# Moving a 16-byte step from the copies of an expert unit's result to the weight loads of its scatter

## Chip, cores and metric

The kernel runs on one core of a Trainium2 chip. The metric is the device time of one execution in microseconds (us), as the median of several runs.

## The reference, cut to what matters

Two groups of 128 tokens (a prompt and a sample, model width D = 1024) pass through the same two layers. Each layer has a modulated norm, four parallel mixers, an output projection, and then a mixture of experts: 64 experts, of which each token takes 6, and one shared expert. The part that matters here:

```python
gate = sum(one_hot(idx, 64) * wts)                       # 256 tokens x 64 experts
hid = silu(einsum('btd,edf->btef', h, w_gate)) * einsum('btd,edf->btef', h, w_up) * gate[..., None]
routed = einsum('btef,efd->btd', hid, w_down)            # w_gate, w_up: 64 x 1024 x 256; w_down: 64 x 256 x 1024
x = x + g2 * (routed + shared)
```

## The kernel before

**Units.** In each layer the experts are ordered by load and cut into 22 units (`WORK`) of 128 slots each: units 0, 1 hold two experts with 64 slots each, units 2, 3 one expert with 128, units 4 to 10 two experts with 64, units 11 to 21 four experts with 32. A slot is one token that goes to one expert.

**Weights.** The weights of one expert come from HBM as three ring slots of 1 MB (128 partitions x 2048 fp32), each by two transfers of 512 KB: two slots with a half of gate and up each ("h0" and "h1"), and one with the down matrix. The ring has 8 slots. SyncE issues the transfers in a fixed order (L482), and before each it waits until TensorE has released the slot that lies 8 back (`unit_used`). So TensorE sets when a transfer may start, and the transfers set when TensorE may go on.

**One unit on TensorE,** in program order: gate and up of the unit's slots (L1145; h0, then h1), half of a gather that fetches the tokens of a later unit (L1077), the *scatter of the unit before* (`scatter()`, L1084), four transposes (L630), the other half of the gather (L1077), and the down product (L1174). The last two units have no gather.

**The result.** The down product leaves 128 slots x 1024 columns in banks 6 and 7 of PSUM, in the order of D. ScalarE scales it by the slot's gate and rounds it to fp32r as `y_hi` (L1422). VectorE then makes the remainder `y_lo` (L1804). The scatter adds both to the sum of the layer, which lies in banks 0 to 3 with D on the partitions: for each of 8 blocks of 128 columns and for both parts one matmul of 128 x 128 weights (the block of `y_hi` or `y_lo`) by 256 columns of `slotT` (which token a slot belongs to), 16 in all. There are 23 scatters in a layer: one in each unit (that of unit 0 adds zeros) and one behind the last unit.

**The blocks.** Block b of the sum holds not 128 neighbouring columns of D but every fourth of one half: column `h*512 + 4*p + c` lies on partition p of block `b = 4*h + c`. Before, the two copies turn their output into that order (`by_block`), so that the weights of the scatter are 128 neighbouring columns. Elsewhere in the same kernel weights are taken from the ring with that step of 4 fp32 values: in the output projection (L979) and in the down product of the shared expert (L1100).

Of the kernel before, what the change touches and what calls it, by code (L numbers as in the profile page):

```python
# [20 lines left out]
F32 = mybir.dt.float32  # L21
I32 = mybir.dt.int32
ALU = mybir.AluOpType
ACT = mybir.ActivationFunctionType
AX_X = mybir.AxisListType.X

P = 128
# [4 lines left out]
BH, BL = 2, 4  # L32
HROWS = P * BL
# [3 lines left out]
TT = NG * T  # L37
# [161 lines left out]
def build(nc, a, out):  # L199

    ctx = ExitStack()
    with ctx:
# [47 lines left out]
        gslot = sb("gslot", [P, 1])  # L250
# [85 lines left out]
        slotT = sb("slotT", [P, TT], F32R)  # L336
# [3 lines left out]
        y_hi = sb("y_hi", [P, D], F32R)  # L340
        y_lo = sb("y_lo", [P, D], F32R)
# [12 lines left out]
        ps = ctx.enter_context(nc.psum_tensor("ps", [P, 8, 512], F32))  # L354
        B = lambda i: ps[:, i, :]


        by_block = lambda y: y[:].rearrange("s (b q) -> s q b", b=BL)
        y_rows = ps[:, 6:8, :].rearrange("s h n -> s (h n)").rearrange("s (q b) -> s q b", b=BL)
        y_at = lambda b: ((b % BL) * BH + b // BL) * P  # L360


        by_pair = lambda x: x.rearrange("s (f p) -> s p f", f=2)
# [7 lines left out]
        S = {}  # L371
# [254 lines left out]
        def _(pe):  # L626
            mm = nc.tensor.matmul
# [24 lines left out]
            for l in range(DEPTH):  # L652
# [48 lines left out]
                for j in range(3):  # L701
                    c = tr(ps[0:(P if j < 2 else NOPE + ROPE), 1, j * P:(j + 1) * P],
                           kcache[:, j, 0:(P if j < 2 else NOPE + ROPE)])
# [40 lines left out]
                for j in range(N_IN):  # L744
                    w = in_unit(j)
                    if j == 1:
# [3 lines left out]
                        for b in range(KB):  # L750
                            m = mm(ps[NOPE:NOPE + ROPE, bank, TT:2 * TT], w[:, b, KVL:KVL + ROPE], hT[:, b, :],
                                   start=(b == 0), stop=(b == KB - 1))
                    elif j in (5, 7):
                        m = token_major(j, w)
                    elif j == 8:

                        bank = into(8)
                        for h in range(SH):
                            r, c = h // 2, h % 2
                            for b in range(KB):  # L760
                                m = mm(ps[64 * r:64 * r + 64, bank, c * TT:(c + 1) * TT], w[:, b, h * SD:(h + 1) * SD],  # L761
                                       hT[:, b, :], start=(b == 0), stop=(b == KB - 1))
                    elif j == 9:
# [3 lines left out]
                        m = token_major(10, w)  # L767
                    else:
                        m = feature_major(j, lambda h, b, w=w: w[:, b, h * P:(h + 1) * P])
# [13 lines left out]
                for g in range(NG):  # L783
                    for cb in range(2):
                        m = mm(ps[:, 6 + g, cb * 256:(cb + 1) * 256], u2(U_FN)[:, g, cb * P:(cb + 1) * P], C["dft"],
                               start=True, stop=True)
# [8 lines left out]
                for h in range(MH):  # L795
                    for b in range(2):
                        m = mm(ps[0:HQ, h // 2, (h % 2) * TT:(h % 2 + 1) * TT], wq[:, b, h * HQ:(h + 1) * HQ], cqn[:, b, :],
                               start=(b == 0), stop=(b == 1))
# [6 lines left out]
                for n in range(3):  # L805
                    m = mm(ps[:, 2 + n // 2, (n % 2) * 256:(n % 2 + 1) * 256], ckvT[:, n, :], wkv[:, :, NOPE:],
                           start=True, stop=True)
# [6 lines left out]
                for cb in range(2):  # L814
                    for h, m_ in enumerate(("fcos", "fsin")):
                        m = mm(ps[:, 6, cb * TT:(cb + 1) * TT], C[m_], F1[:, cb, h].rearrange("p g t -> p (g t)"),
                               start=(h == 0), stop=(h == 1))
# [5 lines left out]
                for h, bank in enumerate((4, 5, 0, 1)):  # L823
                    m = mm(ps[0:NOPE, bank, 0:3 * T], wkv[:, h, 0:NOPE], ckvT[:].rearrange("p n t -> p (n t)"),
                           start=True, stop=True)
# [3 lines left out]
                for ob in range(2):  # L829
                    for cb in range(2):  # L830
                        m = mm(ps[:, 7, ob * TT:(ob + 1) * TT], fnw[:, cb, ob * P:(ob + 1) * P], F2[:, cb, :],
                               start=(cb == 0), stop=(cb == 1))
# [45 lines left out]
                for h in range(SH):  # L878
                    r, c = h // 2, h % 2
                    q = u2(U_SQ)[64 * r:64 * r + 64, c, :]  # L880
# [3 lines left out]
                    m = score(ps[:, 2 + r, c * TT + T:(c + 1) * TT], q[:, T:TT], kcT[64 * r:64 * r + 64, :])  # L884
# [20 lines left out]
                for h in range(MH):  # L905
                    r, c = h // 2, h % 2
                    score(ps[:, 4 + r, c * T:(c + 1) * T], qT[:, h, 0:T], kT[:, h, 0, :])
                    m = score(ps[:, 2 + r, c * TT:(c + 1) * TT], qT[:, h, T:TT], kT[:, h, 1:3, :].rearrange("p n t -> p (n t)"))
# [29 lines left out]
                for n in range(4):  # L938
                    m = tr(ps[:, 2, n * P:(n + 1) * P], KD[:, n, :])
# [3 lines left out]
                for n in range(4):  # L943
                    for r in range(2):
                        h = 2 * (n % 2) + r
                        m = mm(ps[64 * r:64 * r + 64, 3, n * HD:(n + 1) * HD], KDt[:, n, 64 * r:64 * r + 64],
                               Vh[:, n // 2, 0, h * HD:(h + 1) * HD], start=True, stop=True)
# [12 lines left out]
                for d in range(2):  # L960
                    for q in range(HP):
                        for g in range(NG):
                            n = (d * HP + q) * NG + g
                            for r in range(2):
                                h = 2 * q + r
                                o = ps[64 * r:64 * r + 64, 2 * d + r, (q * NG + g) * T:(q * NG + g + 1) * T]
                                if g == 1:
                                    mm(o, s0[64 * r:64 * r + 64, d, q, :], QD[64 * r:64 * r + 64, d * HP + q, :],
                                       start=True, stop=False)
                                m = mm(o, Vh[:, d, g, h * HD:(h + 1) * HD], AT[:, r * 8 + n, :],  # L970
                                       start=(g == 0), stop=True)
# [22 lines left out]
                for k in range(N_OUT - 1):  # L994
                    unit_full(pe, l, U_OUT + k)
                    for j in range(N_OUT):
                        m = project(k, j)
# [4 lines left out]
                for j in range(N_OUT):  # L1002
                    m = project(N_OUT - 1, j)
# [15 lines left out]
                for g in range(NG):  # L1019
                    for b in range(KB):  # L1020
                        wait(pe, "h_ready" if g == 0 else "h_ready_lat", l, KB + b + 1)
                        m = mm(ps[:, 6, g * NE:(g + 1) * NE], hT[:, b, g * T:(g + 1) * T], wr[:, b, :],
                               start=(b == 0), stop=(b == KB - 1))
# [3 lines left out]
                for g in range(NG):  # L1027
                    for b in range(KB):
                        m = tr(ps[:, 2 * g + b // 4, (b % 4) * P:(b % 4 + 1) * P], hT[:, b, g * T:(g + 1) * T])
                m.then_inc(S["h_turned"][0], 1)  # L1030

                for i in range(2):
# [4 lines left out]
                    for h in range(2):  # L1037
                        for b in range(KB):
                            m = mm(ps[:, 4 + i, h * TT:(h + 1) * TT], w[:, b, h * P:(h + 1) * P], hT[:, b, :],  # L1039
                                   start=(b == 0), stop=(b == KB - 1))  # L1040
                    used(m)
                    if i == 0:
# [7 lines left out]
                        for g in range(NG):  # L1050
                            o = ps[:, 7, g * NE:(g + 1) * NE]
                            m = mm(o, C["before"], sel[:, g, :], start=True, stop=(g == 0))
                            if g == 1:
                                m = mm(o, C["ones"], sel[:, 0, :], start=False, stop=True)
# [3 lines left out]
                for g in range(NG):  # L1058
                    m = tr(ps[:, 6, g * P:(g + 1) * P], rg[:, g].rearrange("t k e -> t (k e)"))
# [20 lines left out]
                def scatter():  # L1080

                    for b in range(KB):
                        for part in (y_hi, y_lo):
                            m = mm(ps[:, b // 2, (b % 2) * TT:(b % 2 + 1) * TT], part[:, y_at(b):y_at(b) + P], slotT[:],  # L1084
                                   start=False, stop=False, skip_group_check=True)
                    m.then_inc(S["scattered"][0], 1)

# [114 lines left out]
        def _(act):  # L1202
            fn = nc.scalar.activation
# [17 lines left out]
            for l in range(DEPTH):  # L1221
# [185 lines left out]
                for u in range(NU):  # L1407
                    n = WORK[u][1]
                    unit_done(act, l, unit_of(u, "in", 1, n - 1))
                    fn(silu_g[:, 0:256], ps[:, 5, 0:256], ACT.Silu).then_inc(S["silu_done"][0], 1)  # L1410
                    wait(act, "turned", l, u + 1)
                    fn(hidT[:].rearrange("p f t -> p (f t)"), ps[:, 5, 0:256], ACT.Copy).then_inc(S["hidT_copied"][0], 1)

                    if u // 2 + 1 < NBUF:
                        wait(act, "gathered", l, 4 + 2 * u + 2)
                        i = 2 * (u % 2) + 1
                        fn(hslots[:, 1 - (u // 2) % 2, 2 * i:2 * i + 2, :].rearrange("p b n -> p (b n)"), B(4), ACT.Copy)\
                            .then_inc(S["gather_copied"][0], 1)

                    unit_done(act, l, unit_of(u, "down", 0, n - 1))  # L1420
                    wait(act, "slotT_ready", l, u + 2)
                    fn(by_block(y_hi), y_rows, ACT.Copy, scale=gslot[:, 0:1])\  # L1422
                        .then_inc(S["yhi_done"][0], 1)
                wait(act, "over_listed", l, 1)
                over_visits(act, l, visit)
# [14 lines left out]
        def _(dve):  # L1440
# [52 lines left out]
            for l in range(DEPTH):  # L1493
# [288 lines left out]
                for u in range(NU):  # L1782
                    buf = (u // 2) % 2
                    wait(dve, "silu_done", l, u + 1)
                    v.tensor_tensor(by_pair(hid[:, 0:256]), of_pair(ps[:, 5, 256:512]), of_pair(silu_g[:, 0:256]), ALU.mult)\  # L1785
                        .then_inc(S["hid_ready"][0], 1)

                    if u // 2 + 1 < NBUF:
                        copy_fill(1 - buf, 2 * (u % 2), 4 + 2 * u + 1)

                    wait(dve, "turned", l, u + 1)

                    if u // 2 + 1 < NBUF:
                        wait(dve, "gather_copied", l, 4 + 2 * u + 2)
                    else:
                        wait(dve, "hidT_copied", l, u + 1)
                    v.tensor_scalar(slotT[:], ps[:, 5, 256:512], 0.0, None, ALU.is_gt)
                    v.tensor_reduce(gslot[:], ps[:, 5, 256:512], AX_X, ALU.max).then_inc(S["slotT_ready"][0], 1)
                    if u % 2 == 1 and u + 3 < NU:
                        places(u + 3)  # L1800
                        places(u + 4) if u + 4 < NU else None

                    wait(dve, "yhi_done", l, u + 1)
                    v.scalar_tensor_tensor(by_block(y_lo), y_rows, gslot[:, 0:1],  # L1804
                                           by_block(y_hi).bitcast(F32), ALU.mult, ALU.subtract).then_inc(S["y_ready"][0], 1)
                over_visits(dve, l, visit)
                wait(dve, "sums_done", l, 1)
                for j in range(KB // 2):
# [44 lines left out]
```

## Time and profile before

| what | value |
|---|---|
| median of 3 runs | 1691.3 us (1685.61 to 1691.63) |
| the profiled execution, its own time | 1691.84 us |
| its span, first to last instruction | 1689.7 us |
| TensorE matmul busy | 1317.2 us, 78% of the span |
| TensorE weight load busy (overlaps the matmul) | 780.7 us, 46% |
| VectorE busy, ScalarE busy | 378.8 us (22%), 296.5 us (18%) |
| bytes moved, mean rate | 496.54 MB, 294 GB/s |
| mean granted TensorE clock | 0.873 |

The share of an engine is a mean over stages with different limits. The experts of the first layer run from 356.5 to 868 us of the span, those of the second from 1149 to 1663 us. A "unit" in what follows is one of the 22 of `WORK`.

### The profile page before, as it was taken

Reading aid. Unit: us, or ns where it says so; the run is one execution under the profiler, and the core shown is the slowest. Engines: PE = TensorE matmul, PEld = TensorE weight load, DVE = VectorE, ACT = ScalarE, POOL = GpSimd, SP = SyncE. Lnnn points to the kernel's source line nnn. Section 1 sums busy time; section 2 is a strip of 40 time slices with the busy share of each in tenths; the row PEclk is TensorE's granted clock in tenths of the full one; section 3 lists DMA queues with packets and bytes.
Section 4 is the critical chain, followed back from the end, with each engine's and each line's share of the span. In section 5 each row is a group of like instructions: output and inputs, shape, how many; then the busy total and the mean of one; then the engine's idle time right before and its main releaser. Section 6 shows DMA issues by size and latency. Waiting matters only on the chain.

```text
span 1689.7 us, 19581 instructions
## 1 busy us (share of the span) xinstructions
PE 1317.2 (78%) x7713; PEld 780.7 (46%) x7713; DVE 378.8 (22%) x708; ACT 296.5 (18%) x465; POOL 42.1 (2%) x77
## 2 busy tenths in 40 slices
PE   5899999889997656555559979989999656566564
PEld 2775557855553223222137757875555223222222
DVE  1103300533332111111030051252233101111103
ACT  1123311202221001101011251121222101101002
POOL 2000000110000000000000000000000000000000
PEclk9899899899998788788779975879999787788877
DMA  9736687268999999999983300217799999999990
GB/s 347 237 125 230 247 314 289 81 239 305 392 408 406 400 395 392 402 407 406 404 291 112 113 31 3 80 70 282 293 397 409 397 404 392 407 406 409 405 390 35
DMA packets 152685, 496.54 MB, mean 294 GB/s; under 512 B 16126, under 2 KB 36714, under 8 KB 152464
## 3 DMA queue, kind: packets, MB, share of 16 engines
q1 hardware_dynamic: 150064, 490.39, 75.5%
q0 software_dynamic: 2528, 4.88, 1.0%
q8 instruction: 63, 1.03, 0.2%
q14 instruction: 30, 0.25, 0.0%
HBM read 493.46 MB, written 1.74 MB: 293 GB/s over the span
## 4 chain that ended last, share of the span: by engine, by line
PE 61%; DMA 25%; SPq 7%; DVE 3%; ACT 2%; issue 2%; POOL 0%; DVEq 0%; POOLq 0%
PE ps L1145 16%; DMA ring<-in_moe_w_up 16%; DMA ring<-in_moe_w_down 8%; PE ps L1174 7%; SPq L482 7%; PE ps L685 4%; PE ps L733 4%; PE ps L979 4%; PE ps L1077 3%; PE ps L1084 3%; PE ps L916 3%; PE ps L740 2%; PE ps L630 2%; PE ps L1039 2%; PE ps L761 2%
## 5 line engine op out<-in xcount | busy, mean ns | idle before, releaser
L1145 PE MATMUL ps<-ring,hslots 128*32 128x512 f32 (+2 forms) x2048 | 398.4, 772 | 243.4 <-DMA ring<-in_moe_w_up 242.7
L1145 PEld LDWEIGHTS ps<-ring,hslots 128*32 128x32 f32 (+2 forms) x2048 | 115.8, 147 | 520.5 <-issue 519.4
L1174 PE MATMUL ps<-ring,hidT 128*32 128x512 f32 (+2 forms) x1024 | 163.6, 610 | 25.2 <-DMA ring<-in_moe_w_down 25.2
L1785 DVE TENSOR_TENSOR hid<-ps,silu_g 128x256 f32<-128x256 f32 x44 | 27.6, 626 | 487.3 <-ACT silu_g L1410 487.3
L1804 DVE SCALAR_TENSOR_TENSOR y_lo<-ps,gslot,y_hi 128x1024 fp32r<-128x1024 f32 x44 | 87.3, 1985 | 187.9 <-ACT y_hi L1422 187.9
L1410 ACT ACTIVATE silu_g<-ps 128x256 f32<-128x256 f32 x44 | 16.9, 384 | 588.8 <-PE ps L1145 588.8
L1422 ACT ACTIVATE y_hi<-ps,gslot 128x1024 fp32r<-128x1024 f32 x44 | 88.9, 2021 | 163.9 <-PE ps L1174 163.9
L1077 PE MATMUL ps<-sel,h_hi 128*128 128x256 f32 x352 | 96.9, 309 | 6.6 <-DVE selw L1742 4.5
L1174 PEld LDWEIGHTS ps<-ring,hidT 128*32 128x32 f32 (+2 forms) x1024 | 50.3, 121 | 106.8 <-issue 99.7
L1084 PE MATMUL ps<-slotT,y_hi 128*128 128x256 f32 x368 | 91.6, 286 | 8.3 <-DVE y_lo L1804 8.3
L685 PE MATMUL ps<-ring,scond 128*32 128x256 f32 x768 | 89.5, 633 | 2.9 <-DMA ring<-in_w_ada 2.9
L1084 PE MATMUL ps<-slotT,y_lo 128*128 128x256 f32 x368 | 91.3, 285 | 0.0
L1077 PE MATMUL ps<-sel,h_lo 128*128 128x256 f32 x352 | 86.8, 280 | 0.0
L733 PE MATMUL ps<-HX,ring 128*128 128x256 f32 x320 | 74.8, 396 | 14.9 <-ACT krT L1225 14.9
L1077 PEld LDWEIGHTS ps<-sel,h_hi 128*128 128x128 f32 x352 | 66.3, 188 | 39.3 <-issue 31.3
L1084 PEld LDWEIGHTS ps<-slotT,y_hi 128*128 128x128 f32 x368 | 70.8, 192 | 13.9 <-DVE y_lo L1804 10.1
L733 PEld LDWEIGHTS ps<-HX,ring 128*128 128x128 f32 x320 | 63.6, 200 | 25.5 <-issue 16.2
L1084 PEld LDWEIGHTS ps<-slotT,y_lo 128*128 128x128 f32 x368 | 71.0, 193 | 0.0
L1077 PEld LDWEIGHTS ps<-sel,h_lo 128*128 128x128 f32 x352 | 66.4, 189 | 1.1 <-issue 1.0
L979 PEld LDWEIGHTS ps<-OT,ring 128*128 128x128 f32 x256 | 60.6, 329 | 2.4 <-issue 1.9
L979 PE MATMUL ps<-OT,ring 128*128 128x256 f32 x256 | 61.4, 403 | 0.0
L685 PEld LDWEIGHTS ps<-ring,scond 128*32 128x32 f32 x768 | 27.4, 127 | 60.2 <-issue 52.0
(327 smaller groups left out, 1225.0 us busy)
## 6 DMA issues: line engine op xcount, KB each, us to landing
ring<-in_moe_w_gate SPq DMA_DIRECT2D x256, 512.0 KB, 7.8
ring<-in_moe_w_up SPq DMA_DIRECT2D x256, 512.0 KB, 9.5
ring<-in_moe_w_down SPq DMA_DIRECT2D x256, 512.0 KB, 8.7
ring<-in_w_ada SPq DMA_DIRECT2D x96, 512.0 KB, 8.1
ring<-in_w_in SPq DMA_DIRECT2D x36, 512.0 KB, 7.9
ring<-in_w_out SPq DMA_DIRECT2D x16, 512.0 KB, 4.1
ring<-in_sh_w_gate SPq DMA_DIRECT2D x4, 512.0 KB, 5.3
ring<-in_sh_w_up SPq DMA_DIRECT2D x4, 512.0 KB, 5.5
```

The costliest lines, as they stand in the source:

```text
L482: sp.dma_start(dst, src).then_inc(s, 16)
L630: return nc.tensor.transpose(o, i, ident[0:n, 0:n])
L685: m = mm(o, scond[:, b, :], cols[:, 2 * (c % 2):2 * (c % 2) + 2], start=(b == 0), stop=(b == KB - 1))
L733: m = mm(ps[:, bank, h * TT:(h + 1) * TT], lhs(h, b), hT[:, b, :], start=(b == 0), stop=(b == KB - 1))
L916: m = mm(ps[0:w, 6 - 2 * r + n // 4, (n % 4) * T + j * CK:(n % 4) * T + (j + 1) * CK], Kt[64 * r:64 * r + 64, j, n, 0:w], Qt[64 * r:64 * r ...
L979: m = mm(ps[:, OUT_BANK[j], h * TT:(h + 1) * TT], block(w[:, i], 2 * j + h), OT[:, OUT_ORDER[2 * k + i], :], start=(k == 0 and h == 0 and ...
L1077: m = mm(o, part[:, g, b * P:(b + 1) * P], sel01[:, buf, g, :], start=(n == 0), stop=(n == 3))
L1084: m = mm(ps[:, b // 2, (b % 2) * TT:(b % 2 + 1) * TT], part[:, y_at(b):y_at(b) + P], slotT[:], start=False, stop=False, skip_group_check=True)
L1145: m = mm(ps[s * e:s * e + s, 5, :], hslots[:, buf, 4 * h + b, at + s * e:at + s * e + s], w[:, :, b, :], start=(h == 0 and b == 0), stop=( ...
L1174: m = mm(ps[s * e:s * e + s, 6 + c, :], hidT[:, f, s * e:s * e + s], w[:, f, c * 512:(c + 1) * 512], start=(f == 0), stop=(f == 1))
L1422: fn(by_block(y_hi), y_rows, ACT.Copy, scale=gslot[:, 0:1])\
L1804: v.scalar_tensor_tensor(by_block(y_lo), y_rows, gslot[:, 0:1], by_block(y_hi).bitcast(F32), ALU.mult, ALU.subtract).then_inc(S["y_ready"] ...
```

## The change

`y_hi` and `y_lo` keep the order that the result has in PSUM: both copies read and write 1024 neighbouring columns. The scatter picks the block out of them instead: its weights are 128 columns with a step of 4 fp32r values, 16 bytes. Nothing else differs: the same number of instructions on each engine, in the same order, with the same waits.

```diff
-        by_block = lambda y: y[:].rearrange("s (b q) -> s q b", b=BL)
-        y_rows = ps[:, 6:8, :].rearrange("s h n -> s (h n)").rearrange("s (q b) -> s q b", b=BL)
-        y_at = lambda b: ((b % BL) * BH + b // BL) * P
+        y_block = lambda y, b: y[:, (b // BL) * HROWS:(b // BL + 1) * HROWS].rearrange("s (p c) -> s c p", c=BL)[:, b % BL]
+        y_rows = ps[:, 6:8, :].rearrange("s h n -> s (h n)")
...
-                            m = mm(ps[:, b // 2, (b % 2) * TT:(b % 2 + 1) * TT], part[:, y_at(b):y_at(b) + P], slotT[:],
+                            m = mm(ps[:, b // 2, (b % 2) * TT:(b % 2 + 1) * TT], y_block(part, b), slotT[:],
                                    start=False, stop=False, skip_group_check=True)
...
-                    fn(by_block(y_hi), y_rows, ACT.Copy, scale=gslot[:, 0:1])\
+                    fn(y_hi[:], y_rows, ACT.Copy, scale=gslot[:, 0:1])\
                         .then_inc(S["yhi_done"][0], 1)
...
-                    v.scalar_tensor_tensor(by_block(y_lo), y_rows, gslot[:, 0:1],
-                                           by_block(y_hi).bitcast(F32), ALU.mult, ALU.subtract).then_inc(S["y_ready"][0], 1)
+                    v.scalar_tensor_tensor(y_lo[:], y_rows, gslot[:, 0:1],
+                                           y_hi[:].bitcast(F32), ALU.mult, ALU.subtract).then_inc(S["y_ready"][0], 1)
```

## Rows read from the trace of the kernel before

**Rows 1.** Chain in order of time, unit 0, 356 to 372: start, us, what.

```profile
356.54 7.09 PE ps L1145 x32
...
364.76 1.91 PE ps L1084 x16
...
371.63 6.87 PE ps L1145 x32
```

**Rows 2.** Windows, projection, units 3 and 6: length, engines busy, clock, DMA share, GB/s.

```profile
272.00:302.00 30.00, 30.00 (x132) 30.00 (x129) 5.19 (x15) 0.60 (x1) 0.00 (x0) 1.00 0.59 226
...
401.25:415.80 14.55, 14.55 (x63) 8.53 (x63) 5.48 (x9) 3.41 (x4) 0.00 (x0) 1.00 0.63 217
445.70:460.60 14.90, 14.90 (x86) 7.66 (x84) 4.10 (x5) 3.42 (x4) 0.00 (x0) 1.00 1.03 409
```

**Rows 3.** TensorE's waits, 520 to 868: us in total, times, longest.

```profile
PE ps L1145 <- DMA ring<-in_moe_w_up: 121.1, 22, 6.7
PE ps L1174 <- DMA ring<-in_moe_w_down: 13.7, 10, 2.7
PE ps L1084 <- DVE y_lo L1804: 4.2, 1, 4.2
```

**Rows 4.** Instruction groups, shapes apart: count, busy us, mean ns, idle before.

```profile
L1084 PEld LDWEIGHTS ps<-slotT,y_hi 128*128 128x128 f32 x368 | 70.8, 192 | 13.9 <-DVE y_lo L1804 10.1 <-issue 3.8
L740 PEld LDWEIGHTS ps<-ring,HX 128*128 128x128 f32 x192 | 36.5, 190 | 5.0
L979 PEld LDWEIGHTS ps<-OT,ring 128*128 128x128 f32 x256 | 60.6, 329 | 2.4 <-issue 1.9
L1100 PEld LDWEIGHTS ps<-hid,ring 128*128 128x128 f32 x64 | 16.1, 329 | 0.4
L1422 ACT ACTIVATE y_hi<-ps,gslot 128x1024 fp32r<-128x1024 f32 x44 | 88.9, 2021 | 163.9 <-PE ps L1174 163.9
L1804 DVE SCALAR_TENSOR_TENSOR y_lo<-ps,gslot,y_hi 128x1024 fp32r<-128x1024 f32 x44 | 87.3, 1985 | 187.9 <-ACT y_hi L1422 187.9
L1225 ACT ACTIVATE h_hi<-ps 128x2048 fp32r<-128x2048 f32 x2 | 3.8, 1877 | 6.3 <-PE ps L630 6.3
L1724 DVE TENSOR_TENSOR h_lo<-ps,h_hi 128x2048 fp32r<-128x2048 f32 x2 | 4.6, 2284 | 0.0
```

**Rows 5.** Timeline, strided loads in a row, and chain, unstrided fp32 stretch.

```profile
274.78 2.90 PEld L979 LDWEIGHTS ps<-OT,ring 128*128 128x128 f32 x12
347.88 1.95 PEld L1100 LDWEIGHTS ps<-hid,ring 128*128 128x128 f32 x8
...
86.16 6.91 PE ps L740 x32
```

**Rows 6.** Timeline of TensorE, end of unit 10 and unit 11, layers 1 and 2.

```profile
516.48 3.65 PE L1174 MATMUL ps<-ring,hidT 128*64 128x512 f32 x16
532.63 6.53 PE L1145 MATMUL ps<-ring,hslots 128*32 128x512 f32 x32 [6.60 <-DMA ring<-in_moe_w_up]
...
1308.90 3.65 PE L1174 MATMUL ps<-ring,hidT 128*64 128x512 f32 x16
1325.87 5.87 PE L1145 MATMUL ps<-ring,hslots 128*32 128x512 f32 x32 [4.90 <-DMA ring<-in_moe_w_up]
```

**Rows 7.** DMA issues, 395 to 416: KB each, median us from issue to landing.

```profile
ring<-in_moe_w_down SPq DMA_DIRECT2D x4, 512.0 KB, 4.2
```

**Rows 8.** Timeline of TensorE, unit 13 of layer 1, and the next.

```profile
607.01 3.64 PE L1174 MATMUL ps<-ring,hidT 128*32 128x512 f32 x32 [1.56 <-DMA ring<-in_moe_w_down]
617.21 3.50 PE L1145 MATMUL ps<-ring,hslots 128*32 128x512 f32 x16 [6.56 <-DMA ring<-in_moe_w_up]
```

**Rows 9.** Chain in order of time, end of layer 1's experts.

```profile
861.09 2.00 ACT y_hi L1422
863.12 1.96 DVE y_lo L1804
865.12 2.93 PE ps L1084 x16
```

## The prediction

> **What bounds the kernel now.** I read the slices of the page first, then the chain in order of time over the experts of a layer, then windows unit by unit, and last the waits and single groups. The page's slices show high transfer rates through most of both expert stages, which looks like a kernel bound by its transfers. The chain corrects that for half the units. In units 0 to 10 each link is TensorE's own: gate and up, half a gather, the scatter, the transposes, the rest of the gather, down, and the next unit's gate and up begins at the same instant [rows 1]. Such a unit takes about 14.9 us (14.55 with one expert), and its scatter 1.91 us, that is 16 matmuls at 0.119 us. The windows of one unit each show TensorE busy throughout at full clock, 2.4 GHz, while the transfers stand idle in part of unit 3 (217 GB/s: the ring is full) and run at 409 GB/s from unit 6 on [rows 2]. Two experts are 6 ring slots of 1.049 MB, 15.4 us at 409 GB/s: a little more than TensorE's 14.9. So until unit 10 TensorE sets the pace and slowly eats the lead of the ring. From unit 11 on (four experts, 12 slots, 31 us of transfers) the transfers set it: TensorE waits for them 135 us in all between 520 and 868 us [rows 3].
>
> **The change part by part.** The copies first. ScalarE's takes 2.02 us and VectorE's 1.99 us at 1024 columns [rows 4]. Unstepped copies of 2048 columns from PSUM to fp32r take 1.88 and 2.28 us [rows 4], so half of that, 0.94 and 1.14 us, bounds the new ones from below, and I take 1.0 and 1.2 us: 1.75 us saved from the pair. Within the stage this is worth nothing: the pair runs under the next unit's 7 us of gate and up, and TensorE waited for `y_lo` once in the layer, for 4.2 us, behind the last unit [rows 1, 3]. If that cover were gone the old pair would cost 4 us a unit; it stays.
>
> Now the weight loads. The trace has no fp32r load with a step, but it has fp32 loads of the same 128 x 128 with and without it. Unstepped ones take 190 ns, and so do the scatter's fp32r loads now (192 ns); with the 16-byte step of the ring they take 329 ns, in two places [rows 4]. A record's length holds latency too, so the pace matters. Twelve loads of the projection span 2.90 us: (2.90 - 0.329) / 11 = 0.234 us each; eight of the shared expert give (1.95 - 0.329) / 7 = 0.232 us [rows 5]. Unstepped fp32 runs at 6.91 / 32 = 0.216 us, the pace of its matmul [rows 5]. These fp32 stages hide nearly all of the slow load behind matmuls of two passes. The scatter's matmuls are half as long: 0.119 us, with nothing left to hide a load of 0.234 us behind. Bounds: from below 0.119 us (the step costs fp32r nothing), from above 0.119 + (0.329 - 0.190) = 0.258 us (all of the longer record is added). I take 0.234, since two rows give a pace for the same shape and step. A scatter then takes 3.74 us, 1.83 us more.
>
> A rule bears on this. The Trainium skill, "SBUF — State Buffer", Specifications (TRN2), says that SBUF has lines of 16 bytes and wants at least two hits in a line for full rate; a step of 16 bytes hits each line once. By it the load is slow whatever the type, and the sum stays as it is. The rows for fp32 agree (329 against 190 ns); no row here shows it for fp32r.
>
> Where the 1.83 us lie: in units 0 to 10 on the path, eleven times a layer, 20.1 us, 40.3 us for both layers. They push unit 10's end back. Then a part comes back. At 14.9 us a unit TensorE had eaten into the ring's lead; at 16.7 us it is slower than the transfers (15.4 us), so the ring is as full as it can be when unit 10 ends. Before, unit 11's second group of weights (h1) let TensorE start 12.5 us after unit 10's end in layer 1 (532.63 - 516.48 - 3.65), and 13.3 us in layer 2 [rows 6]. With a full ring only the last two slots of that group are open when unit 10 ends: a lone transfer of 512 KB (0.524 MB) lands after 4.2 us [rows 7], of which 1.3 are its bytes at 409 GB/s, so 2.9 us of start and 5.1 us for two slots, 8.0 us. From there the transfers run without a gap as before. Given back: 4.5 and 5.3 us, 9.8 us. Cost of the eleven units in both layers: 40.3 - 9.8 = 30.5 us.
>
> In units 11 to 21 the scatter lies in the wait for the down weights. In unit 13 that wait was still 1.56 us behind all the work before it [rows 8]; 1.83 us more makes the down product 0.27 us late. What is late next is the release of its slots, and the transfers that wait for them on SyncE queue behind a group that lands 6.6 us after the down product's end [rows 8]. So I cost it at nothing. If that cover were gone, it would be between 0.27 and 1.83 us in each of 22 units, 6 to 40 us.
>
> Behind the last unit all is exposed: copy, copy, scatter [rows 9]. The copies give 1.75 us. The scatter took 2.93 us, some at the lower clock; at full clock it takes 3.74 us (+0.8), and if the clock falls to its other level, 1.2 GHz, after 1 us, and the load slows with it, about 6.4 us (+3.5). I take +1.5, so -0.25 us a layer, -0.5 us in all (between -1.9 and +3.5).
>
> The sum: 1691.84 + 30.5 - 0.5 = 1721.8 us for a run like the profiled one, which lay 0.5 us above the median of the runs shown; so 1721.3 us.
>
> **The rivals.** *The step costs an fp32r load nothing.* For it: the rows with a step are all fp32 in two passes, and fp32r is loaded for one pass. Against it: unstepped, the two types load equally fast, 192 and 190 ns [rows 4]. Then only the copies behind the last unit remain: 2 x 1.75 = 3.5 us less, 1688 us, no measurable change. It decides below a pace of 0.147 us: there the 0.45 us that a unit loses is just what the ring gives back (22 x 0.45 = 9.8). The Trainium skill, "SBUF — State Buffer", Door 1: The DMA port swizzle, has a sentence that reads this way: it gives 4 fp32 as the step that is still free, by which the time would be this rival's. The fp32 rows (329 against 190 ns) speak against that reading.
>
> *The load is slower, but part is hidden:* a pace between 0.147 and 0.20 us, because loads run ahead under the matmul. For it: the step's whole cost could be seen only where loads bound. Against it: a load of 0.234 us pace has been seen to exceed even a 0.216 us matmul. At 0.175 us: 22 x 0.90 - 9.8 - 1.5 = 8.5 us, 1700 us.
>
> *The transfers' stage pays too.* For it: the cover in unit 13 is 0.3 us short, and a wait that moves there could open gaps between transfers. Against it: 6.6 us of queued transfers behind it. At 0.3 to 1.3 us a unit, 7 to 29 us on top: 1728 to 1750 us.
>
> *The lower clock comes into units 0 to 10,* since the array rests between slow loads. Against it: the projection runs at full clock with such loads [rows 2]. If unit 4's kind of work ran at half clock for a third of the time, each unit would gain some 5 us, 100 us in all: 1820 us.
>
> **How the numbers follow.** The forecast (pace 0.20 to 0.258 us, the rest hidden) gets 0.72; the transfers' stage 0.12; partly hidden loads 0.07; no cost 0.06; clock 0.03. The forecast's own ends: at 0.20 us, 22 x 1.29 - 9.8 - 0.5 = 18 us; at 0.258 us, 22 x 2.22 - 9.8 + 1 = 40 us: 1709 to 1731 us. The range reaches down to 1706 for a part of the partly hidden loads and up to 1740 for the lower half of the third rival. About 0.5% (8.5 us) is what a measurement tells from no change. Slower by more than that: the forecast, the third and the clock, and half of the second, 0.90. Within it: 0.08. Faster: 0.02, for what I have not seen, since even free loads give 0.2%.
>
> **What would show it.** In the changed profile: the scatter's loads at 320 to 340 ns instead of 192, 16 of its matmuls in 3.7 us, the copies at 1.0 and 1.2 us; units 4 to 10 at 16.7 us with the transfers at some 375 GB/s in place of 409; unit 10 of layer 1 ending near 540 us; the wait before unit 11's h0 gone and that before h1 shorter; the length from unit 11 to 21 the same as now. Wrong would be: loads near 192 ns, units below 15.5 us, or a longer stretch behind unit 11.

## The result, and the profile after

The changed kernel takes 1718.86 us (median of 4 runs, 1712.94 to 1722.41) where the kernel before takes 1691.41 us: a ratio of 1.0167, 95% interval 1.013 to 1.0204. The forecast was 1721.3 us, ratio 1.018. The profiled execution took 1722.41 us, its span is 1720.3 us, 30.6 us more than that of before. Lines of the kernel have moved by one: the scatter is L1083, the copies L1421 and L1803, gate and up L1144, down L1173.

The groups of instructions of the changed kernel, shapes apart (count, busy us, mean ns, idle before), against [rows 4]:

```profile
L1083 PEld LDWEIGHTS ps<-slotT,y_lo 128*128 128x128 f32 x368 | 121.4, 330 | 0.0
L1083 PEld LDWEIGHTS ps<-slotT,y_hi 128*128 128x128 f32 x368 | 120.5, 327 | 10.4 <-DVE y_lo L1803 7.0 <-issue 3.4
...
L978 PEld LDWEIGHTS ps<-OT,ring 128*128 128x128 f32 x256 | 60.3, 329 | 2.2 <-issue 1.9
L1803 DVE SCALAR_TENSOR_TENSOR y_lo<-ps,gslot,y_hi 128x1024 fp32r<-128x1024 f32 x44 | 56.5, 1284 | 127.8 <-ACT y_hi L1421 127.8
L1421 ACT ACTIVATE y_hi<-ps,gslot 128x1024 fp32r<-128x1024 f32 x44 | 49.0, 1114 | 143.7 <-PE ps L1173 143.7
```

An fp32r load with the 16-byte step now lasts as long as the stepped fp32 load of the projection (L978). The copies are shorter: ScalarE's by 0.9 us, VectorE's by 0.7 us.

The chain in order of time, unit 0 of layer 1, the end of unit 10 and unit 11's h1, the end of layer 1's experts, and then unit 0, the end of unit 10 and unit 11's h1 of layer 2, against [rows 1, 6, 9]:

```profile
355.76 7.09 PE ps L1144 x32
362.85 1.14 PE ps L1076 x8
363.99 3.74 PE ps L1083 x16
367.73 0.44 PE ps L629 x4
...
372.70 6.87 PE ps L1144 x32
...
535.91 3.63 PE ps L1173 x16
...
548.20 5.00 PE ps L1144 x32
...
879.95 1.12 ACT y_hi L1421
881.10 1.29 DVE y_lo L1803
882.43 4.11 PE ps L1083 x16
...
1161.76 7.09 PE ps L1144 x32
...
1341.89 3.63 PE ps L1173 x16
...
1354.28 6.43 PE ps L1144 x32
```

The scatter is 3.74 us instead of 1.91, and the next link, the transposes, begins when it ends (363.99 + 3.74 = 367.73), so nothing hides it. From the start of unit 0 to the end of unit 10 are 183.8 us (535.91 + 3.63 - 355.76), before 163.6 (516.48 + 3.65 - 356.54); layer 2 repeats it, 1161.76 to 1345.52. Behind unit 10 unit 11's h1 starts after 8.7 us (548.20 - 539.54) in place of 12.5, and in layer 2 after 8.8 in place of 13.3. The windows of units 3 and 6 (length; then the busy time and, in brackets, the number of instructions of TensorE's matmuls, its weight loads, VectorE, ScalarE and GpSimd; then clock, DMA share, GB/s), against [rows 2]:

```profile
405.97:422.35 16.38, 16.38 (x63) 10.36 (x63) 4.78 (x9) 2.48 (x4) 0.00 (x0) 1.00 0.54 192
455.92:472.64 16.72, 16.72 (x87) 9.49 (x84) 3.35 (x5) 2.48 (x4) 0.00 (x0) 1.00 0.94 365
```

Unit 6 takes 16.72 us, TensorE has no gap and full clock, and the transfers, 409 GB/s before, have fallen to 365 (some 375 were forecast): TensorE's unit is now longer than the 15.4 us in which its six ring slots could be filled at 409 GB/s.

The rest of the document compares stretches of many executions. Each is read from the starts of rows like those above. *Units 0-10*: from the first gate-and-up to the end of unit 10's down product. *Gap*: from there to unit 11's h1. *Units 11-21*: from there to the copy behind the last unit. *End*: copies and last scatter. *Between*: from there to layer 2's unit 0. In us:

| execution | units 0-10, l. 1 / 2 | gap | units 11-21 | end | between | span |
|---|---|---|---|---|---|---|
| before | 163.6 / 163.6 | 12.5 / 13.3 | 328.5 / 330.4 | 7.0 / 6.9 | 280.9 | 1689.7 |
| before, again | 163.6 / 163.6 | 13.2 / 13.0 | 333.2 / 330.7 | 7.8 / 6.9 | 281.0 | 1695.3 |
| changed | 183.7 / 183.7 | 8.7 / 8.8 | 331.8 / 333.3 | 6.6 / 6.6 | 275.2 | 1720.3 |
| changed, again | 183.7 / 183.7 | 8.5 / 8.6 | 334.6 / 327.4 | 6.5 / 6.5 | 275.9 | 1718.1 |
| copies only | 163.6 / 163.6 | 13.2 / 13.7 | 331.7 / 329.2 | 4.7 / 6.1 | 276.0 | 1685.6 |
| quarter of the loads | 168.6 / 168.6 | 10.3 / 10.0 | 331.4 / 331.9 | 5.1 / 5.1 | 275.7 | 1690.4 |
| half of the loads | 173.6 / 173.6 | 9.1 / 8.6 | 329.6 / 329.1 | 6.4 / 6.4 | 276.1 | 1694.7 |
| steps of 4 to 32 bytes | 177.1 / 177.1 | 9.3 / 10.0 | 328.4 / 336.9 | 5.9 / 5.9 | 275.2 | 1707.4 |
| early units | 183.7 / 183.7 | 8.3 / 8.0 | 332.0 / 332.9 | 7.3 / 7.0 | 273.2 | 1714.7 |
| late units | 163.6 / 163.6 | 12.2 / 12.5 | 329.8 / 326.6 | 6.6 / 6.6 | 272.9 | 1677.5 |
| loops turned | 163.6 / 163.6 | 12.2 / 13.3 | 329.2 / 326.4 | 4.7 / 6.0 | 276.0 | 1676.7 |
| loops turned, again | 163.6 / 163.6 | 12.4 / 13.5 | 328.9 / 329.9 | 4.7 / 6.1 | 272.5 | 1677.1 |

Units 0-10 repeat to a tenth of a microsecond, and the change moved them by 20.1 us in each layer. Units 11-21 scatter by several us whatever the kernel. The stretch between is 281 us in both executions of the kernel before and 272.5 to 276.1 in the others, which is taken up below.

### The profile page after: what moved, and what is told of

Read it like the earlier page. It is cut to its first block, busy times and chain, and to the rows that moved or that the text cites. A ratio compares the mean times of both kernels' runs of the same rounds, so it can differ in the third digit from the quotient of the medians.

```text
span 1720.3 us, 19581 instructions
## 1 busy us (share of the span) xinstructions
PE 1393.8 (81%) x7713; PEld 857.4 (50%) x7713; DVE 347.7 (20%) x708; ACT 256.8 (15%) x465; POOL 42.2 (2%) x77
## 4 chain that ended last, share of the span: by engine, by line
PE 68%; DMA 19%; SPq 6%; DVE 3%; ACT 2%; issue 2%; POOL 0%; DVEq 0%; POOLq 0%
PE ps L1144 16%; DMA ring<-in_moe_w_up 15%; PE ps L1173 8%; PE ps L1083 8%; SPq L481 5%; PE ps L1076 5%; PE ps L684 4%; PE ps L732 4%; PE ps L978 4%; DMA ring<-in_moe_w_down 3%; PE ps L915 2%; PE ps L739 2%; PE ps L629 2%; PE ps L1038 2%; PE ps L760 2%
## 5 line engine op out<-in xcount | busy, mean ns | idle before, releaser
L1144 PE MATMUL ps<-ring,hslots 128*32 128x512 f32 (+2 forms) x2048 | 400.2, 776 | 219.9 <-DMA ring<-in_moe_w_up 219.1
L1144 PEld LDWEIGHTS ps<-ring,hslots 128*32 128x32 f32 (+2 forms) x2048 | 116.2, 148 | 498.3 <-issue 497.2
L1173 PE MATMUL ps<-ring,hidT 128*32 128x512 f32 (+2 forms) x1024 | 161.7, 602 | 7.6 <-DMA ring<-in_moe_w_down 7.6
L1083 PE MATMUL ps<-slotT,y_hi 128*128 128x256 f32 x368 | 146.8, 399 | 5.2 <-DVE y_lo L1803 5.2
L1083 PE MATMUL ps<-slotT,y_lo 128*128 128x256 f32 x368 | 146.2, 397 | 0.0
L1083 PEld LDWEIGHTS ps<-slotT,y_hi 128*128 128x128 f32 x368 | 120.5, 327 | 10.4 <-DVE y_lo L1803 7.0
L1083 PEld LDWEIGHTS ps<-slotT,y_lo 128*128 128x128 f32 x368 | 121.4, 330 | 0.0
L1173 PEld LDWEIGHTS ps<-ring,hidT 128*32 128x32 f32 (+2 forms) x1024 | 46.8, 120 | 89.7 <-issue 82.6
L1803 DVE SCALAR_TENSOR_TENSOR y_lo<-ps,gslot,y_hi 128x1024 fp32r<-128x1024 f32 x44 | 56.5, 1284 | 127.8 <-ACT y_hi L1421 127.8
L1421 ACT ACTIVATE y_hi<-ps,gslot 128x1024 fp32r<-128x1024 f32 x44 | 49.0, 1114 | 143.7 <-PE ps L1173 143.7
L1796 DVE TENSOR_SCALAR slotT<-ps 128x256 fp32r<-128x256 f32 x44 | 18.7, 424 | 220.2 <-ACT hslots L1416 205.3
L978 PEld LDWEIGHTS ps<-OT,ring 128*128 128x128 f32 x256 | 60.3, 329 | 2.2 <-issue 1.9
L978 PE MATMUL ps<-OT,ring 128*128 128x256 f32 x256 | 60.8, 400 | 0.0
```

Source lines behind the costliest of these rows:

```text
L978: m = mm(ps[:, OUT_BANK[j], h * TT:(h + 1) * TT], block(w[:, i], 2 * j + h), OT[:, OUT_ORDER[2 * k + i], :], start=(k == 0 and h == 0 and ...
L1083: m = mm(ps[:, b // 2, (b % 2) * TT:(b % 2 + 1) * TT], y_block(part, b), slotT[:], start=False, stop=False, skip_group_check=True)
L1144: m = mm(ps[s * e:s * e + s, 5, :], hslots[:, buf, 4 * h + b, at + s * e:at + s * e + s], w[:, :, b, :], start=(h == 0 and b == 0), stop=( ...
L1173: m = mm(ps[s * e:s * e + s, 6 + c, :], hidT[:, f, s * e:s * e + s], w[:, f, c * 512:(c + 1) * 512], start=(f == 0), stop=(f == 1))
L1421: fn(y_hi[:], y_rows, ACT.Copy, scale=gslot[:, 0:1])\
L1803: v.scalar_tensor_tensor(y_lo[:], y_rows, gslot[:, 0:1], y_hi[:].bitcast(F32), ALU.mult, ALU.subtract).then_inc(S["y_ready"][0], 1)
```

## The experiments

### Copies alone

```diff
-                            m = mm(..., y_block(part, b), slotT[:], ...)
+                            m = mm(..., part[:, b * P:(b + 1) * P], slotT[:], ...)
```

> The copies of the changed kernel, but the scatter's weights are 128 neighbouring columns, so that the wrong columns go into each block. Theory A (the weight loads are the whole loss): scatter back at 1.91 us, units 4 to 10 at 14.9 us, and only the copies behind the last unit are worth something, 4.0 us becoming 2.4, twice: 1688 us, ratio to before 0.998. Rival (the unstepped copies take part of the loss, for instance by meeting TensorE's reads of PSUM or SBUF at another time): above 1695 us.

1686.52 us, ratio 0.999 (0.9963 to 1.0017). Units 0-10 are those of before to the hundredth. The chain of unit 4:

```profile
416.27 7.02 PE ps L1144 x32
423.29 1.14 PE ps L1076 x8
424.43 1.91 PE ps L1083 x16
```

The loads with their step are the only other part of the change, so the whole loss lies there, and the shorter copies are worth nothing that the time shows: as forecast, they lie open only at the two ends, which went from 13.8 to 10.8 us together.

### A quarter and a half of the loads

```diff
-                            m = mm(..., y_block(part, b), slotT[:], ...)
+                            m = mm(..., y_block(part, b) if b < 2 else part[:, b * P:(b + 1) * P], slotT[:], ...)
```

(`b < 4` for the half.)

> Copies as in the changed kernel; only blocks 0 and 1, 4 of 16 loads, are read with the step, the other blocks from wrong columns without it. Theory A (the ring gives back up to some 9.8 us in two layers, so that a unit may lose 0.45 us for nothing): scatter about 2.4 us, a unit about 15.35 us, the end of the kernel within 2 us of the copies alone, 1688 to 1690 us. Rival (the time goes with the number of slow loads): a quarter of the way from the copies alone to the changed kernel, some 8 us, 1696 us.

> Copies as in the changed kernel; blocks 0 to 3, 8 of 16 loads, are read with the step, the other blocks from wrong columns without it. Theory A: scatter about 2.83 us, 0.92 us more a unit, 22 x 0.92 - 9.8 = 10 us on the copies alone: 1698 us. Rival (the time goes with the number of slow loads): half of the way, 15 us, 1703 us.

Quarter: 1687.96 us, ratio 0.9984 (0.9955 to 1.0013). Half: 1697.15 us, ratio 1.0044 (1.0011 to 1.0077). The chains of a unit of each:

```profile
426.88 2.36 PE ps L1083 x16
```

```profile
426.80 2.81 PE ps L1083 x16
```

The dose answers as theory A says: from the copies alone to 0, 4, 8 and 16 slow loads the time goes 1686.5, 1688.0, 1697.2 and 1715 to 1719 us. The first quarter costs 1.4 us, the second 9, the other half some 20. The rival, 8 us for each quarter, is out for the first by its time, though not by much; the table is less sharp there. It has units 0-10 longer by 10.1 us with the quarter, and the gaps shorter by 5.5 us than in the kernel before and by 6.6 us than with the copies alone, so some 4 us should be left, and an interval of 5 us either side doesn't tell 1.4 from 4. That a small dose is given back in full was not shown; that it is given back in part was.

### The change in the early units, and in the late ones

```diff
+        kept = lambda u: u < 10
...
-                def scatter():
+                def scatter(kept_):
...
-                            m = mm(..., part[:, y_at(b):y_at(b) + P], slotT[:], ...)
+                            m = mm(..., y_block(part, b) if kept_ else part[:, y_at(b):y_at(b) + P], slotT[:], ...)
...
-                    fn(by_block(y_hi), y_rows, ACT.Copy, scale=gslot[:, 0:1])\
+                    fn(y_hi[:] if kept(u) else by_block(y_hi), y_flat if kept(u) else y_rows, ACT.Copy, scale=gslot[:, 0:1])\
```

(`y_lo` in the same way; `u >= 10` for the late units.)

> The change for the results of units 0 to 9 alone, that is for the scatters that run in units 0 to 10; the rest as before. Theory A (the loss is made where TensorE sets the pace, and the ring gives a part back): eleven scatters of 3.74 us a layer, unit 10 ends 20 us later after the start of unit 0, 4 us of it given back at unit 11, units 11 to 21 as long as before: +31 to 32 us, 1722 us. Rival B (units 11 to 21 take part in the loss, as the changed kernel's 3 us a layer there might say): +25 us, and the stretch from unit 11's h1 to the last copies back at 328 to 330 us. If that stretch is again 3 us longer although its scatters are the old ones, its length is not of the scatters' making.

> The change for the results of units 10 to 21 alone, that is for the scatters in units 11 to 21 and the one behind them. Theory A (hidden under the wait for weights): units 0 to 10 at 14.9 us, the stretch behind unless for a us the same, the end 0.4 us shorter a layer: 1689 to 1692 us. Rival B (the transfers' stage pays, because the down product and its releases come later): 3 us more in each layer's stretch from unit 11's h1 to the last copies, 1696 to 1698 us.

Early: 1723.73 us, ratio 1.0228 (1.0167 to 1.0289), the whole loss (four runs, 1716.8 to 1736.9 us). Late: 1685.1 us, ratio 0.9972 (0.9945 to 0.9998), none of it, with twelve slow scatters a layer; it came out below the 1689 to 1692 us that I had expected. Rival B falls: the stretch of units 11-21 is as long with slow scatters in it (329.8, 326.6) as without. Over the table, its six values with the changed scatters (changed kernel twice, late units) average 330.6 us and its twelve with the old pace (before twice, copies alone, early units, loops turned twice) 330.2; the steps kernel, whose scatters lie between the two, has 328.4 and 336.9. TensorE's waits of the late kernel in units 11 to 21 of layer 1 (us in total, times, longest), against [rows 3], show where the slow scatter went:

```profile
PE ps L1148 <- DMA ring<-in_moe_w_up: 110.7, 22, 7.0
...
PE ps L1177 <- DMA ring<-in_moe_w_down: 0.9, 1, 0.9
```

The wait for the down weights, 13.7 us before, is 0.9, and the one for h0 and h1 110.7 in place of 121.1: 23 us less waiting in all, where eleven scatters are 20 us longer. The scatter has eaten waits, and no later wait has grown, which fits the queue of transfers that the prediction counted on. One unit of it, TensorE's timeline around 600 us, against [rows 8]:

```profile
595.81 5.34 PE L1148 MATMUL ps<-ring,hslots 128*32 128x512 f32 x32 [4.86 <-DMA ring<-in_moe_w_up]
...
607.33 3.64 PE L1177 MATMUL ps<-ring,hidT 128*32 128x512 f32 x32
616.80 5.09 PE L1148 MATMUL ps<-ring,hslots 128*32 128x512 f32 x32 [5.82 <-DMA ring<-in_moe_w_up]
```

The down product starts with no wait, 11.5 us behind h1, and the next group still keeps TensorE waiting 5.8 us.

### Loads with steps of 4 to 32 bytes

```diff
-                            m = mm(..., y_block(part, b), slotT[:], ...)
+                            # block b: part[:, 0:(b + 1) * 128], every (b + 1)-th column, a line of code for each b
```

> The scatter's weights of block b are read with a step of b + 1 fp32r values (4 to 32 bytes), wrong columns in seven of eight blocks; all else as in the changed kernel. Theory A (a load is slow when neighbouring columns share too few 16-byte lines): 190 ns at steps of 4 and 8 bytes, where a line is still hit twice or more, about 330 ns at 16 bytes and no more beyond, something between at 12 bytes. The Trainium skill, "SBUF — State Buffer", Specifications (TRN2), says that two hits in a line are wanted; that is this theory. Theory B (the cost grows with the distance): each step longer than the one before, 16 bytes about 330 ns and 32 bytes well above 400 ns. Theory C (any step at all costs the same): 330 ns from 8 bytes on.

The groups by line (L1086 is a step of 4 bytes, each next line 4 bytes more, L1100 is 32), and then the loads of one scatter in order of time, one of each pair left out:

```profile
L1100 PEld LDWEIGHTS ps<-slotT,y_hi 128*128 128x128 f32 x46 | 15.5, 337 | 0.0
...
L1098 PEld LDWEIGHTS ps<-slotT,y_hi 128*128 128x128 f32 x46 | 15.1, 327 | 0.0
...
L1094 PEld LDWEIGHTS ps<-slotT,y_hi 128*128 128x128 f32 x46 | 14.9, 323 | 0.0
...
L1092 PEld LDWEIGHTS ps<-slotT,y_hi 128*128 128x128 f32 x46 | 14.6, 318 | 0.0
...
L1090 PEld LDWEIGHTS ps<-slotT,y_hi 128*128 128x128 f32 x46 | 11.6, 252 | 0.0
...
L1088 PEld LDWEIGHTS ps<-slotT,y_hi 128*128 128x128 f32 x46 | 9.0, 196 | 0.0
...
L1086 PEld LDWEIGHTS ps<-slotT,y_hi 128*128 128x128 f32 x46 | 8.6, 188 | 10.8 <-DVE y_lo L1819 7.0 <-issue 3.7
```

```profile
363.90 0.20 PEld L1088 LDWEIGHTS ps<-slotT,y_hi 128*128 128x128 f32 x1
...
364.14 0.25 PEld L1090 LDWEIGHTS ps<-slotT,y_hi 128*128 128x128 f32 x1
...
364.48 0.32 PEld L1092 LDWEIGHTS ps<-slotT,y_hi 128*128 128x128 f32 x1
...
364.94 0.32 PEld L1094 LDWEIGHTS ps<-slotT,y_hi 128*128 128x128 f32 x1
```

1709.17 us, one execution. Theory A: 188, 196, 252 and 318 ns at 4, 8, 12 and 16 bytes, and from there to 32 bytes no more than 337. The loads of `y_lo` lie within 14 ns of these. The starts give the time of two loads each: 0.24, 0.34 and 0.46 us at 8, 12 and 16 bytes. This is what lines of 16 bytes that want two hits would do (the Trainium skill, "SBUF — State Buffer", Specifications (TRN2)), and the runs agree. The sentence in the Trainium skill, "SBUF — State Buffer", Door 1: The DMA port swizzle, that one can stride 4 fp32 for free, read as a step of 16 bytes, does not hold here (318 against 188 ns). Theories B and C fall: 32 bytes cost hardly more than 16, and 8 bytes next to nothing.

### The loops of the copies turned

```diff
-        by_block = lambda y: y[:].rearrange("s (b q) -> s q b", b=BL)
-        y_rows = ps[:, 6:8, :].rearrange("s h n -> s (h n)").rearrange("s (q b) -> s q b", b=BL)
+        by_block = lambda y: y[:].rearrange("s (b q) -> s b q", b=BL)
+        y_rows = ps[:, 6:8, :].rearrange("s h n -> s (h n)").rearrange("s (q b) -> s b q", b=BL)
```

Made from the kernel before: each copy now walks block by block. It was measured twice.

> The kernel before, with only the order of the copies' loops turned: they still write the blocks, but they write neighbouring columns and read PSUM with the step of 4 fp32 values, where before they read PSUM in a row and wrote SBUF with a step of 1 KB. Theory A (the write's step made the old copies slow): 1.1 and 1.3 us as in the changed kernel, scatter 1.91 us, 1688 us, ratio 0.998. Rival (a step on either side costs the same): copies at 2.0 us again and 1691 us. Second rival (a stepped read of PSUM is slower still): above 2.2 us a copy and 1692 us.

> The kernel before with the copies' loops turned, a second time. Theory A (only the copies behind the last unit of each layer count, 1.6 us each time): ratio to before 0.998, the copies at 1.11 and 1.28 us. Rival (the turned copies give more than the 3 us that lie open): ratio 0.995 again.

1680.88 us, ratio 0.9953 (0.9921 to 0.9984), and then 1682.46 us, ratio 0.9976 (0.9946 to 1.0006). The groups of the second:

```profile
L1804 DVE SCALAR_TENSOR_TENSOR y_lo<-ps,gslot,y_hi 128x1024 fp32r<-128x1024 f32 x44 | 56.5, 1284 | 143.9 <-ACT y_hi L1422 143.9
L1422 ACT ACTIVATE y_hi<-ps,gslot 128x1024 fp32r<-128x1024 f32 x44 | 49.0, 1113 | 159.9 <-PE ps L1174 159.9
```

The copies are as short as the changed kernel's, with the scatter's loads left at 193 ns. So it was never the reordering that made the old copies slow, but on which side its step lay: a step of 16 bytes in the read of PSUM costs nothing, the step of 1 KB on the side of SBUF cost 0.9 and 0.7 us. ScalarE had that step in its write alone; VectorE also read `y_hi` with it, and no run tells what of its 0.7 us is the read's and what the write's. Both intervals hold the 0.998 that the open ends are worth (the second in full, the first at its edge). The second holds the rival's 0.995 as well, so the two are not told apart. This version is ahead of the changed kernel by far, and of the kernel before by the 3 us that the ends show; the time alone does not prove the latter twice.

### Both kernels again

> The changed kernel itself once more, to see which of its differences come again. Theory A: units 0 to 10 at 16.7 us and the scatter at 3.74 us come again to the hundredth, while the stretch between the layers' experts, which was 5.7 us shorter than before, changes with the granted clock from one execution to the next. Rival: the 5.7 us come again, so they belong to the change. Time 1713 to 1722 us.

> The kernel before once more, for a second profile of it. Theory A (the 5 to 6 us by which the stretch between the two layers' experts was shorter in the changed kernel and in seven experiments belong to one execution of the kernel before): the stretch is 273 to 276 us here too, where its first profile had 281, while units 0 to 10 take 163.6 us again. Rival (the changed copies or loads shorten that stretch): 280 to 281 us again.

Changed: 1715.09 us, ratio 1.0153 (1.0092 to 1.0215). Before: one execution, 1697.32 us. The stretch between the layers' experts went against my theory: 281.0 us again in the kernel before, 272.5 to 276.1 in the table's every other execution. Windows of its middle, first of the kernel before, then of the early-units kernel, whose last copies are the old ones:

```profile
995.00:1040.00 45.00, 34.24 (x183) 29.32 (x183) 14.42 (x25) 16.16 (x49) 1.80 (x1) 0.54 0.00 1
```

```profile
1010.00:1048.00 38.00, 27.39 (x185) 23.61 (x185) 14.26 (x25) 16.18 (x49) 1.80 (x1) 0.69 0.00 1
```

The same work (183 and 185 matmuls) takes 45 us at a mean granted clock of 0.54 and 38 us at 0.69: the clock stands at 1.2 GHz almost throughout in one and is back at 2.4 GHz for part of the stretch in the other. It is not the shorter copies at the end, which the early-units kernel does not have; and if every execution of the kernel before lost 5 us there, the copies alone should have come out 8 us faster, where they were 3. The turned loops fit such a loss in their first measurement (9.6 us faster) and not in the second (2.9). Timed executions of the kernel before spread from 1673 to 1699 us. In both traces of the kernel before the clock stays at 1.2 GHz for 41 us there; in the ten others it is back after 10 to 14 us. So a part of the differences to the kernel before may come from this stretch, and what decides its clock stays open.

## Why the prediction was right, point by point

**The pace of the load.** Taken from fp32 loads, 0.234 us; measured for fp32r 3.74 / 16 = 0.234 us. The doubt whether fp32r behaves like fp32 is answered: it does.

**Units 0 to 10.** 20.1 us a layer forecast and found, in both layers and in the early-units kernel alone.

**What the ring gives back.** 4.5 and 5.3 us forecast, 3.8 and 4.5 found: unit 11's h1 comes 8.7 us behind unit 10, not 8.0. The term was mis-sized by 1.5 us in all. The mechanism was as forecast. SyncE's wait between 531 and 542 us in the changed kernel (us in total, times, longest), and its issues around unit 10's end at 539.54:

```profile
SPq L481 <- PE ps L1173: 7.9, 1, 7.9
```

```profile
531.22 0.39 SPq L481 DMA_DIRECT2D ring<-in_moe_w_up  x1
539.65 0.33 SPq L481 DMA_DIRECT2D ring<-in_moe_w_gate  x1
...
541.07 0.38 SPq L481 DMA_DIRECT2D ring<-in_moe_w_up  x1
```

The ring was full: SyncE stood still until unit 10's down product released its slots, and then issued the four transfers that h1 still lacked, one after the other over 1.8 us; h1 starts 8.6 us after the first of them. The second execution, the half of the loads and the early units have gaps of 8.0 to 9.1 us, the steps of 4 to 32 bytes 9.3 and 10.0.

**Units 11 to 21.** Costed at nothing. The profiled execution was 3.3 and 2.9 us longer there, which looked like the third rival and was one of the prediction's own signs of being wrong. The late-units kernel decided: slow scatters there, no longer stretch, while the early-units kernel has old scatters there and 332 to 333 us. The stretch differs from one execution to another.

**The ends.** -0.25 us each, found -0.4 and -0.3: the copies came out at 1.11 and 1.28 us rather than 1.0 and 1.2, and the scatter at 4.11 us, between my bounds. The upper bound, by which the load slows with the clock, does not hold (below).

**The sum.** 40.3 - 8.3 in units 0 to 11, +6.2 in units 11 to 21, -0.7 at the ends, -5.7 between, and -1.2 before and behind make the 30.6 us by which the two spans differ. The two terms that I had not forecast nearly cancel in this pair of profiles. The forecast of 30 us does not owe its size to that: the timed medians lie 25 to 27 us apart, and the terms that belong to the change, 40.3 - 8.3 - 0.7, make 31. The 4 to 6 us between the two are not explained; units 11 to 21 and the stretch between the layers' experts differ by as much from one execution to another. So the mechanism and its terms are shown, but that the forecast came within 3 to 5 us of the time is partly luck.

**The rivals.** Free loads and partly hidden loads fall by the pace; the paying transfers' stage by the late units; the lower clock in units 0 to 10 by the window of unit 6, at 1.00.

## What to carry to other kernels

When a step has to lie somewhere, price each side by what it hides behind: ScalarE and VectorE had 7 us of cover in each unit, TensorE had none, so 1.6 us saved on each copy pair bought nothing and 1.8 us added to each scatter was paid in full where TensorE sets the pace. Look for a third place before trading: reading PSUM with the step cost these two copies nothing at all. And a stage that looks bound by its transfers may still charge for TensorE's work, as far as a ring that TensorE must release decides when transfers start.

## What the runs showed of the hardware that was not expected

The stepped load does not follow TensorE's clock. In the changed kernel's last scatter of layer 1 the granted clock falls to 0.50, that is 1.2 GHz; the window, and two of its loads in the timeline:

```profile
883.50:886.50 3.00, 3.00 (x15) 3.00 (x14) 0.00 (x0) 0.00 (x0) 0.00 (x0) 0.50 1.10 348
```

```profile
885.22 0.33 PEld L1083 LDWEIGHTS ps<-slotT,y_hi 128*128 128x128 f32 x1
885.45 0.33 PEld L1083 LDWEIGHTS ps<-slotT,y_lo 128*128 128x128 f32 x1
```

They are 0.23 us apart and 0.33 us long, as at 2.4 GHz. The kernel before in its last scatter, a window at the lower clock and TensorE's timeline there:

```profile
866.50:867.50 1.00, 1.00 (x7) 1.00 (x6) 0.00 (x0) 0.00 (x0) 0.00 (x0) 0.50 1.10 348
```

```profile
866.57 0.41 PE L1084 MATMUL ps<-slotT,y_hi 128*128 128x256 f32 x1
866.78 0.41 PE L1084 MATMUL ps<-slotT,y_lo 128*128 128x256 f32 x1
```

Here a matmul starts every 0.21 us with no step at all, so at the lower clock the step costs some 0.02 us a matmul, where it costs 0.115 us at 2.4 GHz (0.234 against 0.119).

The cost of a step is not all or nothing: a step of 12 bytes, by which of four columns in a row two lie in the same 16 bytes, costs about half of what 16 bytes cost (252 ns between 196 and 318).
